# RG-LRU gate stage: the square of the decay computed by VectorE instead of ScalarE

### Which function is being tuned?

```python
def rglru_scan(xc, wa, ba, wx, bx, lam):
    ...
    r = jax.nn.sigmoid(jnp.einsum('blhi,hij->blhj', xh, wa.astype(f32)).reshape(bt, L, W) + ba.astype(f32))
    ig = jax.nn.sigmoid(jnp.einsum('blhi,hij->blhj', xh, wx.astype(f32)).reshape(bt, L, W) + bx.astype(f32))
    log_a = -RG_C * r * jax.nn.softplus(-lam.astype(f32))
    a = jnp.exp(log_a)
    bterm = jnp.sqrt(-jnp.expm1(2.0 * log_a)) * (ig * xf)
    ...
    _, h = lax.associative_scan(combine, (a, bterm), axis=1)
    return h
```

### Which lines change?

ScalarE's `Square` of each pair is left out. VectorE multiplies `AT` by itself into `TT`, after the product with the gate (`IT * xcb`) and ahead of the scalar_tensor_tensor that forms `(1 + a*a) * tanh`; it waits for the exp ahead of the multiply and for the tanh behind it. The multiply counts in VectorE's own chain of semaphore steps (23 instead of 19 per pass), and ScalarE's counter has 8 steps per pass instead of 12.

```diff
-    "wo_in3": ("rg_dir", 4 * RH), "wo_gated": ("rg_bo", 2 * RH), "wo_high": ("rg_at", 12 * RH), ...
+    "wo_in3": ("rg_dir", 4 * RH), "wo_gated": ("rg_bo", 2 * RH), "wo_high": ("rg_at", 8 * RH), ...
...
                     nc.scalar.activation(AT[:, s], RT[:, s], ACT.Exp, ...).then_inc(sem("rg_at"), 1)
-                    act.wait_ge(*past("rg_at", 12 * i + (3 * u + 1)))
-                    if u:
-                        act.wait_ge(*past("rg_om", 4 * i + u))
-                    nc.scalar.activation(TT[:, 0:TOK], AT[:, s], ACT.Square).then_inc(sem("rg_at"), 1)
                     nc.scalar.activation(RT[:, s], RT[:, s], ACT.Tanh, ...).then_inc(sem("rg_at"), 1)
...
-            n0, per = link_n[0], 19
+            n0, per = link_n[0], 23
...
                     ilink(V.tensor_tensor(IT[:, s], IT[:, s], xcb[:, s], ALU.mult))
-                    dve.wait_ge(*past("rg_at", 12 * i + (3 * u + 3)))
+                    dve.wait_ge(*past("rg_at", 8 * i + (2 * u + 1)))
+                    ilink(V.tensor_tensor(TT[:, 0:TOK], AT[:, s], AT[:, s], ALU.mult))
+                    dve.wait_ge(*past("rg_at", 8 * i + (2 * u + 2)))
                     V.scalar_tensor_tensor(out=RT[:, s], in0=TT[:, 0:TOK], scalar=1.0, in1=RT[:, s], op0=ALU.add, op1=ALU.mult).then_inc(sem("rg_om"), 1)
                     scan_steps((3, 3, 4, 4)[u])
```

More of the change, by code:

```diff
@@ L93 @@
     "bo_in0": ("y_in0", 16), "bo_in1": ("y_in1", 16), "bo_in2": ("y_in2", 16), "bo_in3": ("y_in3", 16),
-    "wo_in3": ("rg_dir", 4 * RH), "wo_gated": ("rg_bo", 2 * RH), "wo_high": ("rg_at", 12 * RH), "wo_low": ("rg_om", 4 * RH), "mb_in0": ("rg_sq", 4 * RH),
+    "wo_in3": ("rg_dir", 4 * RH), "wo_gated": ("rg_bo", 2 * RH), "wo_high": ("rg_at", 8 * RH), "wo_low": ("rg_om", 4 * RH), "mb_in0": ("rg_sq", 4 * RH),
     "mb_in1": ("rg_sg", 2 * RH), "mb_high": ("rg_gw", 64 * RH), "mb_low": ("eg_ready", 2 * NB), "xb2_in0": ("v_ev", NB), "xb2_in1": ("v_mid", NB),
```

### What does the profiler show before the change?

How to read it: one execution, slowest core, us unless ns; L and a number is a source line. 1 busy time by engine, 2 the same in 40 slices (tenths; PEclk the granted TensorE clock), 3 DMA queues, 4 the chain that set the end, 5 groups by cost and what they waited for, 6 DMA issues and landing times.

```text
span 2884.7 us, 37630 instructions
## 1 busy us (share of the span) xinstructions
PE 2691.8 (93%) x13237; PEld 2064.4 (72%) x13237; DVE 1509.4 (52%) x2338; ACT 819.7 (28%) x989; POOL 980.7 (34%) x1161
## 2 busy tenths in 40 slices
PE   7997889999979999989988999989899999999998
PEld 2457754544447778878876777768888988888787
DVE  3447755888872214432327455685565454655610
ACT  2315625264361103221112111211324132331310
POOL 0009967887500000011232333434443333341000
PEclk9999999999999998999989999999999999999999
DMA  7213320110117566441132222445222131304521
GB/s 293 80 59 110 106 69 24 53 40 22 48 31 239 180 189 209 95 184 34 40 84 75 87 100 102 153 154 210 97 99 75 48 106 56 108 32 147 160 88 44
DMA packets 257689, 297.98 MB, mean 103 GB/s; under 512 B 34929, under 2 KB 217497, under 8 KB 257185
## 3 DMA queue, kind: packets, MB, share of 16 engines
q1 hardware_dynamic: 201568, 206.60, 22.5%
q10 hardware_dynamic: 51168, 73.04, 7.0%
q0 software_dynamic: 4832, 16.78, 2.0%
HBM read 203.09 MB, written 93.29 MB: 103 GB/s over the span
## 4 chain that ended last, share of the span: by engine, by line
PE 68%; DVE 11%; ACT 4%; issue 3%; DMA 1%; POOL 1%; DVEq 0%; ACTq 0%; POOLq 0%; SPq 0%
PE ps L132 59%; PE ps L1220 6%; PE ps L1061 1%; PE ps L1067 1%; DMA arena<-in_mod_w 1%; DVE xc_part L2311 1%; DVE arena L492 1%; DVE arena L2018 1%; DVE s_scan_tmp L2016 1%; DVE s_scan_tmp L2014 1%; DVE arena L2068 0%; ACT arena L1393 0%; ACT L1393 0%; DVE arena L2036 0%; PE ps L1225 0%
## 5 line engine op out<-in xcount | busy, mean ns | idle before, releaser
L132 PE MATMUL ps<-arena,weights 128*128 128x512 f32 (+2 forms) x2432 | 742.8, 478 | 46.2 <-ACT arena L1393 19.6
L132 PEld LDWEIGHTS ps<-arena,weights 128*128 128x128 f32 (+1 forms) x2432 | 394.3, 175 | 385.5 <-issue 323.6
L132 PE MATMUL ps<-h_part,in_weight_parts 128*128 128x512 f32 (+1 forms) x1920 | 414.5, 377 | 14.9 <-DVE arena L2229 9.4
L132 PEld LDWEIGHTS ps<-h_part,in_weight_parts 128*128 128x128 f32 x1920 | 339.9, 191 | 85.6 <-issue 17.2
L132 PE MATMUL ps<-v_part,p_part 128*128 128x512 f32 x1248 | 293.5, 394 | 0.1
L132 PEld LDWEIGHTS ps<-v_part,p_part 128*128 128x128 f32 x1248 | 233.1, 189 | 48.8 <-issue 0.9
L132 PE MATMUL ps<-q_part,xc_part 128*128 128x256 f32 x1920 | 249.9, 290 | 14.7 <-DVE v_part L2311 10.7
L132 PEld LDWEIGHTS ps<-q_part,xc_part 128*128 128x128 f32 x1920 | 239.5, 196 | 16.3 <-DVE v_part L2311 11.5
L1220 PE MATMUL ps<-wo_part,mx_part 128*128 128x512 f32 x768 | 183.8, 400 | 7.1 <-DVE mx_part L2311 6.2
L2637 POOL TENSOR_TENSOR in_weight_parts<-weights,ones 128x1024 fp32r<-128x1024 f32 x32 | 78.9, 2467 | 303.4 <-PE ps L132 186.8
L1220 PEld LDWEIGHTS ps<-wo_part,mx_part 128*128 128x128 f32 x768 | 145.7, 191 | 41.4 <-issue 6.5
(11 more groups left out here) (379 smaller groups left out, 3998.6 us busy)
## 6 DMA issues: line engine op xcount, KB each, us to landing
weights<-in_e_w_in SPq DMA_DIRECT2D x32, 512.0 KB, 4.1
weights<-in_o_w_in SPq DMA_DIRECT2D x32, 512.0 KB, 4.4
s_out_maps<-arena ACTq DMA_DIRECT2D x16, 640.0 KB, 3.0
weights<-in_mod_w POOLq DMA_DIRECT2D x20, 512.0 KB, 4.8
arena<-s_out_maps SPq DMA_DIRECT2D x16, 640.0 KB, 4.3
ml_xcv<-arena ACTq DMA_DIRECT2D x16, 640.0 KB, 3.0
xc_full<-ml_xcv SPq DMA_DIRECT2D x4, 2560.0 KB, 8.9
xm_tiles<-ml_xm SPq DMA_DIRECT2D x16, 640.0 KB, 3.8
```

What stands on the lines that cost most here:

```text
L132: return nc.tensor.matmul(o, lhsT, rhs, start=(k == 0), stop=(k == n - 1))
```

### How fast was the old version?

| What | Before |
|---|---|
| median of 3 runs | 2887.0 us (2885.62 to 2890.07) |
| the profiled execution | 2886.27 us, span 2884.7 us |
| TensorE matmul (PE) busy | 2691.8 us (93%) |
| VectorE (DVE) busy | 1509.4 us (52%) |
| ScalarE (ACT) busy | 819.7 us (28%) |
| GpSimd (POOL) busy | 980.7 us (34%) |
| mean granted TensorE clock | 0.967 |

### What happened to the run time?

The edit cost 0.57% of the run time.

The kernel takes 2903.0 us (2901.97 to 2904.06, 5 runs) against 2887.0 us (2880.82 to 2890.08, 5 runs) for the kernel before on the same chip: a ratio of 1.0057, with a 95% interval of 1.0045 to 1.0068. The change costs 16.0 us at the median.

A forecast was written before the change was run, and what follows sets the result against it. It took ScalarE to set the pace inside a pass and VectorE from the second pair on; 3.1 + 3.1 + 2.5 + 2 = 10.7 us, plus perhaps 1 us for GpSimd, gave 2898.5 us, range 2892.5 to 2904.

The forecast's parts named there:

- The multiply's size, said to be about 1.53 us, and its place on VectorE's path: Gate stage: VectorE gains a multiply of about 1.53 us per pair and keeps the path from the second pair on.
- Pair 0's multiply inside the wait for the tanh: First pair of each pass: VectorE's multiply fits into its wait for the tanh, so it adds nothing.
- Pairs 2 and 3 in the open: Last two pairs of a pass: their multiplies are paid in full, 2 x 1.53, 3.1 us per pass.
- Pair 1's multiply paid by the root coming earlier: Second pair of a pass: ScalarE's root comes earlier without the 1.27 us square, which pays for VectorE's multiply.
- 3.1 us were forecast: Loss for each of the first two passes: 2 x 1.53 us, the multiplies of pairs 2 and 3.
- TensorE's waits for sigmoids shrinking by up to 3.8 us per pass: Inside a pass: up to three times 1.27 us less waiting; the next projection starts early, then waits for VectorE.
- 2.5 us for the third pass and the slack behind it: Third pass: VectorE comes 3.1 us later, TensorE 3.8 us earlier; the 4.03 us idle slack is lost, costing 2.5 us.
- 2 us for the fourth pass's tail: End of fourth pass: TensorE, which waited 7.30 us for what stands behind VectorE's tail, pays some 2 us more.
- GpSimd's scan slowed by a busier VectorE: GpSimd's half of the scan runs slower because VectorE is busier, which may add 1 us.
- The forecast of 10.7 us: Loss summed over the four passes, 3.1 + 3.1 + 2.5 + 2 us, before 1 us for GpSimd.

### Why was the prediction right in its direction, and where its steps failed?

The main cause is VectorE's time: from the second gate pair on VectorE sets the pace of each pass (one head, four gate pairs), and the multiply put 1.62 us more on it per pair. With ScalarE's square kept and a pass of the same size added to VectorE, the kernel took 2905.33 us, like the changed one (2903.0 us); with the square left out on both engines it took 2880.42 us.

- **The multiply's size, said to be about 1.53 us, and its place on VectorE's path: right.** It takes 1.49 us and 0.13 us until the next start. The Trainium skill, page "VectorE: DVE Perf Modes", in its section on the TRN2 errata, gives an fp32 tensor_tensor add of N elements (N + 151) / 0.96 ns; for this multiply of 1280 elements that makes an estimate of 1491 ns, and the trace agrees with 1.49 us.
- **Pair 0's multiply inside the wait for the tanh: right.** In the first pass, with the multiply in pairs 0 and 1 alone, pair 0's product with the root came 20.06 us after VectorE's second product `SG`, as it did with no square at all.
- **Pairs 2 and 3 in the open: right.** With the multiply in them alone the loop took 409.40 us against 399.02 us with no square.
- **Pair 1's multiply paid by the root coming earlier: wrong.** ScalarE's root of pair 0 came only 0.40 us earlier in the first pass (481.06 against 481.46 us), since ScalarE then waits for TensorE instead: its second sigmoid of pair 1 waits 0.70 us for the matmuls. So pair 1 pays too: with the multiply in pairs 0 and 1 alone its product with the root came 1.77 us later in the first pass than with no square, and the kernel took 5.3 us more. The first pass lost 4.77 us by VectorE's last product, where 3.1 us were forecast.
- **TensorE's waits for sigmoids shrinking by up to 3.8 us per pass, so that the next projection starts early: wrong.** TensorE waited 19.8 us for them in the loop, where it had waited 19.6 us. ScalarE cannot run ahead: its root of a pair waits for VectorE's product of that pair, and its sigmoids of pairs 2 and 3 wait for VectorE's scan to free their buffers. Those waits rose from 19.5 to 40.2 us and from 0.2 to 12.2 us.
- **A cost left out: TensorE's slow restart.** VectorE's lateness made TensorE wait 3.51 us ahead of the second pass's gates, and the granted clock then stood at 0.51 from 576 to 582 us. The Trainium skill, page "TensorE: Matmul & The Clock Gate", Part 1, says that idleness sends the array to 1.2 GHz and that activity releases it; the trace agrees with that 0.51. A wait of that length does not always end so: with the multiply in pairs 2 and 3 alone one of 3.53 us was followed by a granted clock of 1.00 (688 to 694 us). The first 72 matmuls took 29.04 us instead of 26.05, and as VectorE waits for pair 0's sigmoids, this came back on its path: its first product with a sigmoid in the second pass waited 4.49 us, against 1.90 us before. The second pass lost 6.77 us (3.1 forecast).
- **2.5 us for the third pass and the slack behind it, and 2 us for the fourth pass's tail: right only in their sum.** The third pass added 4.95 us (from 11.54 to 16.49 us). VectorE's idle time ahead of the second product `SG` of the fourth pass, 4.03 us before, fell to 0.83 us and took up most of it: at that product the lateness was 13.20 us (797.58 to 810.78), so 1.66 us were left. From there to the end it grew by 2.9 us. That the two misses cancel is luck.
- **GpSimd's scan slowed by a busier VectorE: right; 1 us of cost from it: nothing is seen of that.** GpSimd was busy 1001.2 us instead of 980.7 (981.4 with no square on either engine), and the scan ended about 13.7 us later (its closing memset starts at 778.66 instead of 764.97 us). Yet VectorE's stretch from the end of the third pass to the first `SG` of the fourth, which the scan overlaps, took 38.53 us (38.62 before).

Measured along the same marks the sum is 4.77 + 6.77 + 1.66 + 2.90 = 16.1 us. The forecast of 10.7 us, with 1 us for GpSimd, was too low because of pair 1 and the slow restart, which it had not priced; the range up to 2904 us still held the time of 2903.0 us, with 1.0 us to spare.

### What carries over to other kernels?

Moving work from one engine to another is judged at the receiving engine's place on the chain, pair by pair, and not by busy shares: here VectorE was 52% busy over the span and yet set the pace of each pass from its second pair on. Before a gain of the relieved engine is counted, look at what it waits for next; an engine in a handshake with the slower one turns its free time into waits. And a new wait of TensorE can cost more than its length when the work behind it runs at the lower clock and another engine waits for that.

### What was not expected of the hardware?

A wait of 3.51 us on TensorE was followed by a stretch with 0.51 of the clock granted and by 2.99 us more for the same 72 matmuls. Waits of 3.33 and 1.98 us were followed by 1.69 us more, and waits of 3.53, 1.40 and 0.15 us by none. The length of the wait alone does not decide it: in the kernel before, too, waits of 2.81 us inside the passes were followed by blocks of 24 matmuls of 8.86 us in some places and of 10.38 or 10.56 us in others. What decides between these was not tried.

A second thing was seen and not tried further: more work on VectorE went with longer busy time of GpSimd. It rose by 20.5 us with the multiply in all four pairs, and by 21.5 us with the added pass of the same size beside ScalarE's square.
